# Final stage of a one-core decoder step: nine tile buffers loaded ahead, joined expert transfers, and a share of the products moved to ScalarE and GpSimd

## What was changed

In `combine`, each of the nine tiles gets buffers of its own for the residual and for the pair of expert rows, and the loops are unrolled. SyncE issues one load for both expert rows of a tile, for all nine tiles in a row, then the two tails, and then the nine stores, each after its tile's product. ScalarE issues the loads of the residual and the gain. The sums are written over the residual, the products over the first expert rows. The copy of the gates into a small buffer is gone. For the odd tiles (1, 3, 5, 7) the final product is made in two parts: ScalarE multiplies with the reciprocal root (an activation, Copy with a scale), GpSimd multiplies with the gain; for the even tiles VectorE makes it as before. In `program`, the weights' buffers of the earlier stages are given back after the expert stage, so that the nine tiles' buffers find room.

```diff
--- before.py
+++ after.py
@@ -2212,111 +2212,97 @@
         def sem(name):
             return phase_semaphore(nc, t["phase_sems"], f"com_{name}")
 
-        g_final = sb("g_final", [P, D_MODEL])
-        gates_now = [sb(f"gates_now{u}", [P, 2]) for u in range(2)]
-        x = [sb(f"x{u}", [P, D_MODEL]) for u in range(2)]
-        y = [sb(f"y{u}", [P, 2, D_MODEL]) for u in range(2)]
-        one, both, out = [[sb(f"{n}{u}", [P, D_MODEL]) for u in range(2)] for n in ("one", "both", "out")]
-        stat = [sb(f"stat{u}", [P, 4]) for u in range(2)]
-        eps = sb("eps", [P, 1])
-        squares = sb("squares", [P, D_MODEL])
-
-        def pair(name):
-            return [sem(f"{name}{u}") for u in range(2)]
-
-        gain_in, y_in, gates_copied = sem("gain_in"), pair("y_in"), sem("gates_copied")
-        added, summed, squared, rooted, normed, stored = pair("added"), pair("summed"), pair("squared"), pair("rooted"), pair("normed"), pair("stored")
-        tails_in, inverted, eps_set = sem("tails_in"), sem("inverted"), sem("eps_set")
-        PAIRS = PROMPT_TILES // 2
+        g_final, eps = sb("g_final", [P, D_MODEL]), sb("eps", [P, 1])
+        x, y = [sb(f"x{i}", [P, D_MODEL]) for i in range(TILES)], [sb(f"y{i}", [P, TOP_K, D_MODEL]) for i in range(TILES)]
+        squares, stat = sb("squares", [P, D_MODEL]), sb("stat", [P, 3 * TILES])
+        gain_in, x_in, y_in = sem("gain_in"), [sem(f"x_in{i}") for i in range(TILES)], [sem(f"y_in{i}") for i in range(TILES)]
+        eps_set, added, summed, squared, rooted, inverted = sem("eps_set"), sem("added"), sem("summed"), sem("squared"), sem("rooted"), sem("inverted")
+        scaled, normed, tails_in, stored = sem("scaled"), [sem(f"normed{i}") for i in range(TILES)], sem("tails_in"), sem("stored")
 
         def rows_of(i):
-            return N_TOKENS - i * P if isinstance(i, int) and i == TILES - 1 else P
-
-        def by_pairs(eng, step):
-
-            for u in range(2):
-                step(u, u, 0)
-            with eng.Fori(1, PAIRS) as r:
-                for u in range(2):
-                    step(2 * r + u, u, r)
-            step(TILES - 1, 0, PAIRS)
+            return min(P, N_TOKENS - i * P)
+
+        def by_pool(i):
+
+            return i % 2 == 1
 
         with nc.Block() as block:
             @block.sync
             def _(sp):
-                sp.dma_start(g_final[:, :], row_broadcast(t["norm_final"])).then_inc(gain_in, 16)
+                rows = t["expert_rows"][0:TOP_K * ROWS, :].rearrange("(c a p) d -> a p c d", c=TOP_K, p=P)
+                for i in range(TILES):
+                    n = rows_of(i)
+                    sp.dma_start(y[i][0:n, :, :], rows[i][0:n, :, :]).then_inc(y_in[i], 16)
                 new = slice(WINDOW - DEC_SEQ, WINDOW)
                 for out_name, rows in (("sw_k_new", "swk_all"), ("sw_v_new", "swv_all")):
                     sp.dma_start(t[out_name][:, new, :], t[rows][SEQ:N_TOKENS, :].rearrange("(b t) f -> b t f", t=DEC_SEQ)).then_inc(tails_in, 16)
-
-                def step(i, u, r):
+                for i in range(TILES):
                     n = rows_of(i)
-                    wait_apart(sp, t, summed[u], r)
-                    sp.dma_start(x[u][0:n, :], t["x_mid"][bass.ds(i * P, n), :]).then_inc(y_in[u], 16)
-                    for c in range(TOP_K):
-                        sp.dma_start(y[u][0:n, c, :], t["expert_rows"][bass.ds(i * P + c * ROWS, n), :]).then_inc(y_in[u], 16)
-
-                by_pairs(sp, step)
+                    sp.wait_ge(normed[i], 1)
+                    sp.dma_start(t["y_all"][i * P:i * P + n, :], y[i][0:n, 0, :]).then_inc(stored, 16)
                 sp.wait_ge(tails_in, 32)
+                sp.wait_ge(stored, 16 * TILES)
                 sp.wait_ge(t["shifted"], 16 * DEC_BATCH * 2 * SHIFT_PARTS)
 
             @block.vector
             def _(dve):
                 v_ = nc.vector
                 v_.memset(eps[:, :], EPS).then_inc(eps_set, 1)
+
+                def add(i):
+                    n = rows_of(i)
+                    dve.wait_ge(x_in[i], 16)
+                    dve.wait_ge(y_in[i], 16)
+                    v_.scalar_tensor_tensor(x[i][0:n, :], y[i][0:n, 0, :], t["gates"][0:n, 2 * i:2 * i + 1], x[i][0:n, :], ALU.mult, ALU.add).then_inc(added, 1)
+                    dve.wait_ge(added, i + 1)
+                    v_.scalar_tensor_tensor(x[i][0:n, :], y[i][0:n, 1, :], t["gates"][0:n, 2 * i + 1:2 * i + 2], x[i][0:n, :], ALU.mult, ALU.add).then_inc(summed, 1)
+
+                def norm(i):
+                    n, s = rows_of(i), 3 * i
+                    dve.wait_ge(rooted, i + 1)
+                    v_.reciprocal(stat[0:n, s + 2:s + 3], stat[0:n, s + 1:s + 2]).then_inc(inverted, 1)
+                    if not by_pool(i):
+                        dve.wait_ge(inverted, i + 1)
+                        v_.scalar_tensor_tensor(y[i][0:n, 0, :], x[i][0:n, :], stat[0:n, s + 2:s + 3], g_final[0:n, :], ALU.mult, ALU.mult).then_inc(normed[i], 1)
+
+                add(0)
                 dve.wait_ge(gain_in, 16)
-
-                def add(i, u, r):
-                    n = rows_of(i)
-                    dve.wait_ge(y_in[u], 48 * r + 48)
-                    v_.tensor_copy(gates_now[u][:, :], t["gates"][:, bass.ds(2 * i, 2)]).then_inc(gates_copied, 1)
-                    dve.wait_ge(gates_copied, i + 1)
-                    v_.scalar_tensor_tensor(one[u][0:n, :], y[u][0:n, 0, :], gates_now[u][0:n, 0:1], x[u][0:n, :],
-                                            ALU.mult, ALU.add).then_inc(added[u], 1)
-                    dve.wait_ge(added[u], r + 1)
-                    v_.scalar_tensor_tensor(both[u][0:n, :], y[u][0:n, 1, :], gates_now[u][0:n, 1:2], one[u][0:n, :], ALU.mult, ALU.add).then_inc(summed[u], 1)
-
-                def norm(i, u, r):
-                    n = rows_of(i)
-                    dve.wait_ge(rooted[u], r + 1)
-                    v_.reciprocal(stat[u][0:n, 2:3], stat[u][0:n, 1:2]).then_inc(inverted, 1)
-                    dve.wait_ge(inverted, i + 1)
-                    after(dve, stored[u], 16 * r)
-                    v_.scalar_tensor_tensor(out[u][0:n, :], both[u][0:n, :], stat[u][0:n, 2:3], g_final[0:n, :], ALU.mult, ALU.mult).then_inc(normed[u], 1)
-
-                def step(i, u, r):
-                    add(i, u, r)
-                    if not isinstance(i, int) or i > 0:
-                        norm(i - 1, 1 - u, r - 1 + u)
-
-                by_pairs(dve, step)
-                norm(TILES - 1, 0, PAIRS)
+                for i in range(1, TILES):
+                    add(i)
+                    norm(i - 1)
+                norm(TILES - 1)
 
             @block.scalar
             def _(act):
+                act.dma_start(x[0][:, :], t["x_mid"][0:P, :]).then_inc(x_in[0], 16)
+                act.dma_start(g_final[:, :], row_broadcast(t["norm_final"])).then_inc(gain_in, 16)
+                for i in range(1, TILES):
+                    n = rows_of(i)
+                    act.dma_start(x[i][0:n, :], t["x_mid"][i * P:i * P + n, :]).then_inc(x_in[i], 16)
                 act.wait_ge(eps_set, 1)
 
-                def step(i, u, r):
+                def scale(i):
+                    n, s = rows_of(i), 3 * i
+                    if by_pool(i):
+                        act.wait_ge(inverted, i + 1)
+                        nc.scalar.activation(y[i][0:n, 1, :], x[i][0:n, :], ACT.Copy, scale=stat[0:n, s + 2:s + 3]).then_inc(scaled, 1)
+
+                for i in range(TILES):
+                    n, s = rows_of(i), 3 * i
+                    act.wait_ge(summed, i + 1)
+                    nc.scalar.activation(squares[0:n, :], x[i][0:n, :], ACT.Square, accum_out=stat[0:n, s:s + 1]).then_inc(squared, 1)
+                    act.wait_ge(squared, i + 1)
+                    nc.scalar.activation(stat[0:n, s + 1:s + 2], stat[0:n, s:s + 1], ACT.Sqrt, scale=1.0 / D_MODEL, bias=eps[0:n, 0:1]).then_inc(rooted, 1)
+                    if i > 0:
+                        scale(i - 1)
+
+            @block.gpsimd
+            def _(gp):
+                gp.wait_ge(gain_in, 16)
+                for i in range(1, TILES, 2):
                     n = rows_of(i)
-                    act.wait_ge(summed[u], r + 1)
-                    nc.scalar.activation(squares[0:n, :], both[u][0:n, :], ACT.Square, accum_out=stat[u][0:n, 0:1]).then_inc(squared[u], 1)
-                    act.wait_ge(squared[u], r + 1)
-                    nc.scalar.activation(stat[u][0:n, 1:2], stat[u][0:n, 0:1], ACT.Sqrt, scale=1.0 / D_MODEL, bias=eps[0:n, 0:1]).then_inc(rooted[u], 1)
-
-                def store(i, u, r):
-                    n = rows_of(i)
-                    act.wait_ge(normed[u], r + 1)
-                    act.dma_start(t["y_all"][bass.ds(i * P, n), :], out[u][0:n, :]).then_inc(stored[u], 16)
-
-                def both_steps(i, u, r):
-                    step(i, u, r)
-                    if not isinstance(i, int) or i > 0:
-                        store(i - 1, 1 - u, r - 1 + u)
-
```

(13 more changed lines are left out.)

## The computation

```python
TOP_K = 2
def rmsnorm(x, g):
    xf = x.astype(jnp.float32)
    y = xf * lax.rsqrt(jnp.mean(xf * xf, axis=-1, keepdims=True) + RMS_EPS)
    return (y * g.astype(jnp.float32)).astype(x.dtype)
...
    hp = hp + hier_moe(hp, ...)      # per token: sum over its 2 experts of gate * expert row
    y_prompt = rmsnorm(hp, norm_final)
    y_sample = rmsnorm(hs, norm_final)
```

## The kernel as it stood

| what | us |
|---|---|
| time before, median of 3 runs | 1934.85 (1934.57 to 1945.05) |
| time of the profiled execution | 1937.88 |
| span of the profiled execution | 1936.1 |
| first load of the last stage issued, from the span's start | 1870.59 |
| last product of the last stage begins | 1930.83 |

### Its profile

How to read it: one execution, slowest core, us unless ns; L and a number is a source line. 1 busy time by engine, 2 the same in 40 slices (tenths; PEclk the granted TensorE clock), 3 DMA queues, 4 the chain that set the end, 5 groups by cost and what they waited for, 6 DMA issues and landing times. The chain is left out here.

```text
span 1936.1 us, 28824 instructions
## 1 busy us (share of the span) xinstructions
PE 1566.3 (81%) x11257; PEld 774.3 (40%) x11257; DVE 563.5 (29%) x1698; ACT 419.4 (22%) x893; POOL 227.8 (12%) x280
## 2 busy tenths in 40 slices
PE   6699999599988768887556699839999999989640
PEld 3345445255544345555333355532333333322210
DVE  0222222266666412323222155530110011000016
ACT  1112112155555402222111134300100010000002
POOL 0001100000000056665000000000110010000000
PEclk9799999899999959999777899859999999999875
DMA  9598998432322089988399432278999999999738
GB/s 342 196 310 279 320 307 268 104 64 66 109 88 71 23 270 342 355 312 326 128 413 412 139 125 94 90 305 351 403 407 424 412 403 423 405 408 424 295 113 283
DMA packets 136677, 513.61 MB, mean 265 GB/s; under 512 B 24808, under 2 KB 65448, under 8 KB 106152
## 3 DMA queue, kind: packets, MB, share of 16 engines
q1 hardware_dynamic: 110664, 340.88, 46.9%
q0 software_dynamic: 23520, 166.48, 24.1%
q10 hardware_dynamic: 2384, 4.72, 0.7%
HBM read 462.91 MB, written 116.23 MB: 299 GB/s over the span
## 5 line engine op out<-in xcount | busy, mean ns | idle before, releaser
L405 PE MATMUL a_bank<-a_w_in,a_x_t 128*128 128x512 f32 (+1 forms) x576 | 232.7, 565 | 6.6 <-DVE a_x_t L337 5.9
L830 POOL DMA_INDIRECT lat_turned_pages<-cache_blocks,lat_block_index x128 | 121.3, 947 | 424.0 <-DVE lat_row_index L992 385.4
L1999 PE MATMUL ex_up_bank<-ex_matrix,ex_x_t 128*32 128x512 f32 x1376 | 156.0, 598 | 8.1 <-DMA ex_matrix<-w_up 8.1
L405 PEld LDWEIGHTS a_bank<-a_w_in,a_x_t 128*128 128x128 f32 x576 | 110.1, 192 | 124.0 <-issue 101.0
L1999 PE MATMUL ex_gate_bank<-ex_matrix,ex_x_t 128*32 128x512 f32 x1376 | 153.5, 595 | 0.0
L1517 PE MATMUL mix_bank<-mix_w_out,mix_o_t 128*128 128x512 f32 x288 | 127.6, 602 | 1.8 <-DVE mix_o_t L1694 1.0
L646 ACT ACTIVATE b_scores<-b_scores,b_low 128x256 f32<-128x256 f32 (+7 forms) x128 | 99.1, 775 | 127.2 <-DVE b_low L697 126.5
L891 PE MATMUL lat_sum_bank<-lat_rows,lat_probs_t 128*64 128x128 f32 x1024 | 72.4, 292 | 36.6 <-DVE lat_probs_t L1018 34.3
L598 PE MATMUL b_turn<-ident,b_scores 128*128 128x128 f32 x576 | 86.5, 280 | 15.5 <-ACT b_probs_t L655 10.9
L2024 PE MATMUL ex_gate_bank<-ex_matrix,ex_hidden_t 128*32 128x512 f32 x688 | 92.1, 595 | 2.8 <-DMA ex_matrix<-w_down 1.3
L2024 PE MATMUL ex_up_bank<-ex_matrix,ex_hidden_t 128*32 128x512 f32 x688 | 91.6, 592 | 0.0
(11 more groups left out here) (367 smaller groups left out, 1851.3 us busy)
## 6 DMA issues: line engine op xcount, KB each, us to landing
ex_matrix<-w_gate SPq DMA_DIRECT2D x62, 1024.0 KB, 9.2
ex_matrix<-w_up SPq DMA_DIRECT2D x62, 1024.0 KB, 12.1
ex_matrix<-w_down SPq DMA_DIRECT2D x62, 1024.0 KB, 12.4
sw_v_new<-state_sw_v POOLq DMA_DIRECT2D x32, 1020.0 KB, 15.3
sw_k_new<-state_sw_k POOLq DMA_DIRECT2D x32, 1020.0 KB, 17.9
win_k_t<-window_k_t SPq DMA_DIRECT2D x8, 2560.0 KB
win_v<-window_v SPq DMA_DIRECT2D x8, 2560.0 KB
com_y<-expert_rows SPq DMA_DIRECT2D x16, 512.0 KB, 6.7
```

The costliest lines, as they stand in the source:

```text
L405: last = mm(proj[n][:, 0:width], x_t[:, k, :], w_in[:, k, c0:c0 + width], start=(k == 0), stop=(k == KC - 1))
L830: gp.indirect_dma_start(out=turned_pages[s][b][:, d, :, :].rearrange("p a n -> p (a n)"), out_offset=None, in_=t["cache_blocks"], in_offse ...
L1999: last = mm(banks[p][strip(j), :], x_t[p][:, k, strip(j)], chunk(m, j, k, 0), start=(k == 0), stop=(k == KC - 1))
```

## Measured

Change in run time: -0.39%.

In 20 executions of each kernel, spread over several sessions, the changed kernel took 1930.79 us (median; 1925.17 to 1942.13) and the kernel before 1938.28 us (1933.5 to 1949.79). The ratio is 0.9961, 95% interval 0.9946 to 0.9976: 7.5 us faster, between 0.2% and 0.5%. The forecast had been reckoned from the median of 1934.85 known then; the further executions of the kernel before put its median 3.4 us higher.

What follows compares the result with a forecast made beforehand. Transfers were taken to bound the last stage: loads from 1872.7 take 35 us to 1908, tile 7's store follows at 1916, stores land near 1920, span ends near 1921 instead of 1936.1; predicted 1920 us, range 1913 to 1930.

Steps and rivals of the forecast that it cites:

- VectorE's work at 31 us: Last stage: VectorE, with 18 multiply-adds and 5 products, has some 31 us of work in 36 and keeps up.
- GpSimd's part at 2 us at the end: Last stage, tile 7: an estimated 2 us of GpSimd work before that tile's store at 1916.
- its way to end slower: Last stage: later tiles' residuals crowd out the first tiles' rows; arithmetic slides behind the loads, giving a time of 1937 us.
- Its other half: Same slower case: ScalarE is held in its issues until the deep queues drain.
- 14.1 MB of loads were to end at 1908: Last stage: loads flow from near 1872.7 at about 400 GB/s, taking 35 us, to 1908.
- The tail behind the issue of tile 7's store: End of last stage: tile 7's store at 1916, it and the last landing near 1920, span end near 1921.
- a DMA share near 1 from 1875 on: Last stage of the kernel before: transfers bound it from 1875, while VectorE works some 4 us in 6.
- the work behind the last sums: Last tile's data near 1908; multiply-adds, square, root, ScalarE's share and GpSimd put tile 7's store at 1916.

## Review

### Why the prediction was wrong

The forecast was 1920 us, 15 us less than before, with a range of 1913 to 1930; the kernel took 1930.79, 7.5 us less than before. The direction held, and a change within 1% had the largest chance; the size was twice what came. Of the 10.8 us between 1920 and 1930.79, 8.2 are the stage's end in the trace (1929.2 for a forecast 1921), and this is explained below; 3.4 are the kernel before, whose median had been taken from three executions and was too low by that much; and 0.8 go the other way, as the whole times fell by 7.5 us and the stage by 6.7.

**The main cause: GpSimd's multiply holds up VectorE.** The change moves four of nine final products to ScalarE and GpSimd. The forecast put VectorE's work at 31 us, where it had been busy 36.9 before, and GpSimd's part at 2 us at the end. It did not price what the two engines do to each other. In the changed kernel, three VectorE instructions of 1.28 us that met a GpSimd multiply took 3.24, 3.17 and 3.37 us; 5.9 us more in all, where the four products moved away had been 5.1. VectorE was busy 35.95 us in the stage, where 31 had been put; with all nine products on it, it was busy 35.10.

With all products put back on VectorE and all else kept, the last stage took 53.65 us instead of 58.8 and the whole kernel 1926.34 us: VectorE came to the last tile 2.0 us sooner, the work behind that tile's sums took 2.2 us less without the pass through ScalarE and GpSimd, and the stores at the end 0.9 less. (The pass through ScalarE and GpSimd had been priced in the forecast; the lengthening had not.) With GpSimd's instruction kept but cut from 1024 to 64 columns, the rest of its output left out, VectorE's longest product fell from 3.370 to 1.344 us, its busy time to 30.10 us and the stage to 52.85; the last tile's sums began 3.9 us sooner. This excludes the transfers as a cause: in all three kernels the last load landed 39.1 to 39.6 us after the stage's first issue. It is not a matter of both engines reading the gain either: the instruction of 3.24 us is a multiply-add that does not read it. The durations look like exclusion, not like sharing: each of the three VectorE instructions that began while a GpSimd multiply ran ended 1.1 us after the multiply's end, with overlaps of 2.1 to 2.3 us; the one of 1.344 us did so too, at a multiply of 0.32 us. The rows behind this reading, of the changed kernel:

```profile
L2258 DVE SCALAR_TENSOR_TENSOR com_x<-com_y,gates,com_x x9: 1277/1284/3244, 1879.4 to 1917.7; 128x1024 f32<-128x1024 f32 x8, 64x1024 f32<-64x1024 f32 x1
...
L2266 DVE SCALAR_TENSOR_TENSOR com_y<-com_x,com_stat,com_g_final x5: 1277/1285/3370, 1886.0 to 1920.8; 128x1024 f32<-128x1024 f32 x4, 64x1024 f32<-64x1024 f32 x1
...
L2305 POOL TENSOR_TENSOR com_y<-com_y,com_g_final x4: 2346/2579/3128, 1893.5 to 1921.6; 128x1024 f32<-128x1024 f32 x4
...
  DMA com_y<-expert_rows: 13.7, 5
```

The Trainium skill, SBUF — State Buffer, section Who interferes with whom, says that a VectorE instruction with two inputs in SBUF contends with a GpSimd instruction that reads SBUF, and that this contention is an exclusive lock; its section Summary: rules for kernel authors says that the second one to issue blocks fully until the first is done. By that rule this product (sums and gain as inputs) would wait for the whole multiply; the trace agrees, with 3.17 us for 1.28. It goes the other way too in this trace: the multiply of 1893.48 began during a VectorE sum that ended at 1894.41, and took 3.13 us where the shortest took 2.35:

```profile
1893.13 1.28 DVE L2256 SCALAR_TENSOR_TENSOR com_x<-com_y,gates,com_x 128x1024 f32<-128x1024 f32 x1 [2.27 <-DMA com_y<-expert_rows]
1893.48 3.13 POOL L2305 TENSOR_TENSOR com_y<-com_y,com_g_final 128x1024 f32<-128x1024 f32 x1 [30.29 <-ACT com_y L2288]
...
1894.45 3.24 DVE L2258 SCALAR_TENSOR_TENSOR com_x<-com_y,gates,com_x 128x1024 f32<-128x1024 f32 x1
```

**The step that failed in the sum** was that VectorE "has some 31 us of work in 36 and keeps up". The 31 us hold without the lengthening (30.10 with the short GpSimd instruction) but were 35.95 with it, and a total says nothing of when the work can be done. VectorE waited 13.7 us for loads, 7.6 of it for the first tile and the rest between tiles whose sums began 5 us apart (1878.1, 1883.2, 1888.2, 1893.1); the last four tiles then landed within 8 us, from 1902.0 to 1909.9. The last tile's sums began at 1916.44, 6.5 us behind its landing. Of these, 1.9 + 2.1 = 4.0 are the two lengthened products behind tile 5, and the other 2.5 are backlog from the order of arrival: with the short GpSimd instruction the sums still began 2.5 us behind the landing, and with the loads in tile order and all products on VectorE 0.4 us behind it. The lengthened instruction of 3.24 us, ahead of tile 4, cost nothing, as VectorE would else have waited for that tile's load. The forecast had the sums begin at the landing. It did name late arrivals as its way to end slower, and gave this a small chance; it came in part. Its other half did not: ScalarE was through with its issues at 1876.0. With the residual loads issued in tile order on the queue of the expert rows the last tile's sums began 3.3 us sooner and the stage took 55.5 us instead of 58.8. One term was mis-sized too: the 2 us put for GpSimd had no row behind it, and its multiply took 2.35 to 3.13 us.

**What held.** The transfers after the change: 14.1 MB of loads were to end at 1908 and ended at 1909.9; the rates were 410 to 419 GB/s in most stretches. The stores did stand behind the loads: the first was issued at 1893.59 and landed 18.2 us later, behind the last load. The tail behind the issue of tile 7's store was 4.9 us, as reckoned (1916 to 1921, 5 us). What the forecast said of the kernel before was too even: a DMA share near 1 from 1875 on held for the stretches that it used, but the share was 0.74 from 1880 to 1885, 0.87 from 1909 to 1915 and 0.32 from 1926 to 1932. Such gaps were part of what the buffers could win.

**The account.** Span end forecast 1921, measured 1929.2: 1.9 us from the later landing, 4.0 from the lengthened products, 2.5 from the backlog of arrivals, which makes 8.4; the work behind the last sums, 7.8 us where 8 had been put, takes 0.2 back, and the sum is the 8.2 measured. With loads in tile order and all products on VectorE the kernel took 1921.68 us and the stage 51.2, which is 14.3 us under the 65.5 of before: nearly the 15 us of the forecast are to be had from the buffers and the loads alone, without moving a product. That this comes near the forecast is no merit of its working, which had the products moved. The change splits into two parts by these runs, each stage read from one trace: loads and buffers -11.9 us (65.5 to 53.65), products moved to ScalarE and GpSimd +5.2 us (53.65 to 58.8), together -6.7.

### What to carry to other kernels

Work moved from VectorE to GpSimd was not free for VectorE here, and gave it back nothing: look for VectorE instructions of the same form whose time is much above their median, and lay GpSimd's timeline beside them, before a saving is booked. When a total of work fits in a total of time, ask when the work can start: loads issued all at once on two queues shared the transfers (50.0% and 49.3% of the engines' time from 1874.4 to 1880), so early tiles came late; issue them in the order in which they are used, on one queue. And once a bottleneck is relieved, follow the last item to the end: here its data had landed 6.5 us before anyone took it up.

### What the runs showed of the hardware

A GpSimd multiply of 128x1024 float32 took 2.35 us at the least and up to 3.24 us when it had to wait, against 1.28 us for a VectorE instruction with two such inputs; the 64-column one still took 0.32 to 1.11 us.

The transfer rate fell to about half in two short stretches of the changed kernel, with the DMA share still above 1 (the third line is for comparison):

```profile
1897.00:1899.00 2.00, 0.00 (x0) 0.00 (x0) 1.96 (x3) 1.24 (x3) 0.00 (x0) 0.50 1.04 221
1907.00:1908.00 1.00, 0.00 (x0) 0.00 (x0) 1.00 (x2) 0.00 (x0) 0.00 (x0) 0.50 1.06 217
1910.00:1912.00 2.00, 0.00 (x0) 0.00 (x0) 1.97 (x4) 1.47 (x4) 0.00 (x0) 0.50 1.02 416
```

The first stretch ends with the landing of the last residual tile (1899.9), the second with that of the last expert tile (1909.9), and both of these tiles have 64 rows instead of 128; the kernel with the loads in tile order and the products moved has one such stretch, 209 to 233 GB/s from 1905 to 1908, where the two follow each other. The Trainium skill, SBUF — State Buffer, section Door 1: The DMA port swizzle, says that partitions 0 to 63 reach only half of the ports, about 218 GB/s. The trace agrees with 217 to 221. No run here changed the shape of the last tile, so this is read from the trace and was not tried; as an estimate from these rates, the 0.79 MB of both tiles (256 KB and 512 KB) cost about 1.7 us (3.6 us at 220 GB/s, 1.9 at 416), which would be most of the 1.9 us by which the last load landed later than forecast.
